# Second attention: the source of the compressed keys and values stored transposed, modulation rows on three 32-column tiles

## What was changed

The source of the compression keeps only even tokens of each stacked pair, and keeps them as (token modulo 8 pairs, group of 16 tokens), so that the 15 blocks of one step lie side by side; VectorE (keys) and ScalarE (values) write it in eight pieces of 64x128 in place of four of 64x512. The modulation product loads 32 columns per tile in place of 2 (the 30 others are later columns, or zeros at the end), which fills rows 0 to 95 of the bank; one ScalarE copy of 96 rows takes the place of three copies of 2 rows, and it stands before the exponentials of its step in place of after the copy of the turned ones.

```diff
-        cact = sb("cact", [P, 3 * KT])
+        cact = sb("cact", [P, 3 * KT + 30])
...
-        cmp_src = [ar(11296, 1280).rearrange("p (g n) -> p g n", g=5), ar(8192, 1280).rearrange("p (g n) -> p g n", g=5)]
+        cmp_src = [ar(o, 640).rearrange("p (g c a) -> p g c a", g=5, c=8) for o in (11296, 8192)]
...
+        def every_other(ap, first):
+
+            return ap[:, first:T:2].rearrange("p (a c) -> p c a", c=8)
...
                         if p:
-                            pe.wait_ge(s_rowc, 3 * p)
+                            pe.wait_ge(s_rowc, p)
+                    pair = cact[:, KT + 2 * k:KT + 2 * k + 32]
                     for x in range(3):
-                        mm = pe.matmul(psum[32 * x:32 * x + 2, 0, :], c2[:, k, :], ada2_step.w[x][:, k, :], start=(k == 0),
+                        mm = pe.matmul(psum[32 * x:32 * x + 32, 0, :], pair, ada2_step.w[x][:, k, :], start=(k == 0),
                                        stop=(k == KT - 1), skip_group_check=True)
                         if k == KT - 1:
-                            mm.then_inc(s_row, 1)
-                            freed[f"ada2.{3 * p + x}"] = (s_row, 3 * p + x + 1)
+                            freed[f"ada2.{3 * p + x}"] = (s_row, p + 1)
+                    if k == KT - 1:
+                        mm.then_inc(s_row, 1)
...
-                pe.wait_ge(s_rowc, 12)
+                pe.wait_ge(s_rowc, 4)
...
                             mm = pe.matmul(b[r:r + HD, 75 * cb:75 * cb + 75], w[:, j, P * cb + r:P * cb + r + HD],
-                                           cmp_src[n][:, :, 2 * j:2 * j + 16 * NCMP - 15:16],
+                                           cmp_src[n][:, :, j % 8, j // 8:j // 8 + NCMP],
...
                 for i in range(2):
-                    for x in range(2):
-                        ins = act.activation(cmp_src[1][HD * x:HD * x + HD, i:4:2, 0:T - x], b[HD * i:HD * i + HD, :, x:T],
-                                             ACT.Copy)
+                    for g in range(2):
+                        for x in range(2):
+                            ins = act.activation(cmp_src[1][HD * x:HD * x + HD, 2 * g + i], every_other(b[HD * i:HD * i + HD, g], x),
+                                                 ACT.Copy)
...
-                def row_copy(c):
-                    r = 32 * (c % 3)
-                    act.wait_ge(s_row, c + 1)
-                    act.activation(mod_rows[c // 3][r:r + 2, :], psum[r:r + 2, 0, :], ACT.Copy).then_inc(s_rowc, 1)
+                def rows_copy(p):
+                    act.wait_ge(s_row, p + 1)
+                    act.activation(mod_rows[p][0:96, :], psum[0:96, 0, :], ACT.Copy).then_inc(s_rowc, 1)
...
                 for s in range(n + 1):
+                    if kind == "nsa" and s >= 7 and (s % 6 == 1 or s == n):
+                        rows_copy((s - 2) // 6)
                     if s < n:
                         exponentials(s)
                     if s >= 1:
                         turned_copy(s - 1)
-                    if kind == "nsa" and s >= 7 and (s % 6 == 1 or s == n):
-                        for x in range(3):
-                            row_copy((s - 2) // 6 * 3 + x)
...
                 for i in range(2):
-                    for s in range(2):
-                        h = slice(HD * i, HD * i + HD)
-                        ins = tt(cmp_src[0][HD * s:HD * s + HD, i:4:2, 0:T - s], x[h, :, s:T], y[h, :, s:T], ALU.add)
+                    for g in range(2):
+                        for s in range(2):
+                            h = slice(HD * i, HD * i + HD)
+                            ins = tt(cmp_src[0][HD * s:HD * s + HD, 2 * g + i], every_other(x[h, g], s),
+                                     every_other(y[h, g], s), ALU.add)
...
+            V(dve.memset(cact[:, 3 * KT:3 * KT + 30], 0.0))
...
-                V(dve.memset(cmp_src[n][:, 4, :], 0.0))
-                V(dve.tensor_copy(cmp_src[n][:, 4, 0:32:2], pk(terms)))
+                V(dve.memset(cmp_src[n][:, 4, :, :], 0.0))
+                V(dve.tensor_copy(cmp_src[n][:, 4, :, 0:2], pk(terms).rearrange("p (a c) -> p c a", a=2)))
```

More of the change, by code:

```diff
@@ L897, in _ @@
             pe.wait_ge(consts, 1)
-            c2 = cact[:, KT:3 * KT].rearrange("p (k a) -> p k a", a=2)
             norm()
@@ L1330, in activate_c @@
                 co = OFF["c"][0]
-                act.activation(cact[:], pack[:, co:co + 3 * KT], ACT.Silu).then_inc(s_cact, 1)
+                act.activation(cact[:, 0:3 * KT], pack[:, co:co + 3 * KT], ACT.Silu).then_inc(s_cact, 1)
             def h_pairs(v):
```

## The program it belongs to

```python
def compress_blocks(x, blk_idx, pe, w1, w2):      # x: 256 tokens, 4 heads of 64
    n_cmp = blk_idx.shape[0]                      # 15 blocks of 32 tokens, one every 16
    xb = x[:, blk_idx] + pe[None, None, :, None, :]
    xb = jnp.transpose(xb, (0, 1, 3, 2, 4)).reshape(bsz, n_cmp, N_KV_HEADS, CMP_LEN * HEAD_DIM)
    return jax.nn.gelu(xb @ w1) @ w2              # w1: 2048 x 256
...
kc = compress_blocks(k_cmp, blk_idx, pe_k, w1_k, w2_k)
vc = compress_blocks(v_cmp, blk_idx, pe_v, w1_v, w2_v)
...
# second block: silu(c) and silu(c_ctx), two vectors of 1024, times a 1024 x 6144 matrix, plus a bias
```

## Baseline

| what | us |
|---|---|
| median of 3 runs | 2077.28 |
| profiled execution, span | 2080.4 |
| TensorE busy | 1938.5 (93%) |
| VectorE busy | 572.8 (28%) |
| ScalarE busy | 445.3 (21%) |
| share of TensorE in the chain that ended last | 74% |
| stretch 479.0 to 496.6 (compression, L1041): TensorE busy / VectorE / ScalarE | 17.52 / 0.59 / 2.60 |
| stretch 499 to 527 (query projection): TensorE busy / VectorE / ScalarE | 28.00 / 6.64 / 8.93 |
| stretch 537 to 560 (part of the attention): TensorE busy / VectorE / ScalarE, granted clock | 22.80 / 10.53 / 12.29, 0.81 |

### Its profile

The page is one execution under the profiler, slowest core; times in us unless marked ns, Lnnn a source line. Parts: engine busy times, 40 slices in busy tenths (PEclk is TensorE's granted clock), DMA queues, the critical chain, the costliest instruction groups (busy, mean ns, idle before and its releaser), DMA issues.

```text
span 2080.4 us, 70905 instructions
## 1 busy us (share of the span) xinstructions
PE 1938.5 (93%) x32806; PEld 1704.7 (82%) x32807; DVE 572.8 (28%) x1309; ACT 445.3 (21%) x886; POOL 24.7 (1%) x44
## 2 busy tenths in 40 slices
PE   7879999999999999999999999999999999778988
PEld 4668888888557899999999999999998787656666
DVE  2687733341452401000010101010104253411222
ACT  3351000042653211111111111111113422311112
POOL 0000000000010000000000000000000000000000
PEclk9999999999899899999999999999999989899999
DMA  9617878734464598998999999999995213385895
GB/s 399 234 64 283 348 312 330 287 121 162 192 247 190 204 384 346 390 391 354 423 398 422 403 422 400 422 399 423 404 423 214 81 42 121 131 354 242 339 411 238
DMA packets 68328, 621.58 MB, mean 299 GB/s; under 512 B 7584, under 2 KB 7840, under 8 KB 8480
## 3 DMA queue, kind: packets, MB, share of 16 engines
q1 hardware_dynamic: 64224, 566.80, 67.2%
q0 software_dynamic: 3456, 50.33, 5.9%
q10 hardware_dynamic: 576, 3.42, 0.4%
HBM read 619.47 MB, written 1.05 MB: 298 GB/s over the span
## 4 chain that ended last, share of the span: by engine, by line
PE 74%; DMA 17%; DVE 4%; ACT 3%; issue 1%; SPq 0%; DVEq 0%; POOL 0%; ACTq 0%; POOLq 0%
PE psum L754 28%; DMA ring<-in_moe_w_up 11%; PE psum L552 9%; DMA ring<-in_w_up 4%; PE psum L836 4%; PE psum L651 4%; PE psum L668 4%; PE psum L677 4%; PE psum L740 2%; PE psum L886 2%; PE psum L507 1%; PE psum L531 1%; PE psum L1272 1%; DMA ring<-in_w_ada.0 1%; PE psum L813 1%
## 5 line engine op out<-in xcount | busy, mean ns | idle before, releaser
L754 PE MATMUL psum<-uT,ring 128*64 128x80 f32 (+1 forms) x14336 | 545.6, 237 | 14.2 <-DMA ring<-in_moe_w_up 11.5
L754 PEld LDWEIGHTS psum<-uT,ring 128*64 128x64 f32 x14336 | 528.6, 137 | 26.9 <-DMA ring<-in_moe_w_up 18.3
L754 PE MATMUL psum<-arena,ring 128*64 128x80 f32 (+1 forms) x7168 | 270.5, 236 | 2.4 <-issue 1.9
L754 PEld LDWEIGHTS psum<-arena,ring 128*64 128x64 f32 x7168 | 264.8, 137 | 2.7 <-issue 2.1
L1859 DVE TENSOR_TENSOR arena<-arena,psum 128x288 f32<-128x288 f32 x56 | 25.4, 454 | 691.0 <-PE psum L754 691.0
L1459 ACT ACTIVATE arena<-psum 128x384 f32<-128x384 f32 x56 | 27.5, 490 | 662.5 <-PE psum L754 662.5
L836 PE MATMUL psum<-ring,uT 128*32 128x128 f32 x3584 | 110.7, 286 | 34.1 <-DMA ring<-in_w_up 19.0
L836 PEld LDWEIGHTS psum<-ring,uT 128*32 128x32 f32 x3584 | 104.8, 115 | 45.9 <-DMA ring<-in_w_up 20.5
L1690 DVE SCALAR_TENSOR_TENSOR arena<-ring,cact,arena 128x512 f32<-128x512 f32 x168 | 126.3, 752 | 5.7
L552 PE MATMUL psum<-uT,ring 128*128 128x256 f32 (+1 forms) x496 | 112.5, 388 | 11.2 <-ACT arena L1355 9.3
L552 PEld LDWEIGHTS psum<-uT,ring 128*128 128x128 f32 (+1 forms) x496 | 94.8, 193 | 27.6 <-issue 8.4
(11 more groups left out here) (432 smaller groups left out, 1817.1 us busy)
## 6 DMA issues: line engine op xcount, KB each, us to landing
ring<-in_moe_w_gate SPq DMA_DIRECT2D x112, 1024.0 KB, 9.4
ring<-in_moe_w_up SPq DMA_DIRECT2D x112, 1024.0 KB, 9.4
ring<-in_moe_w_down SPq DMA_DIRECT2D x112, 1024.0 KB, 10.6
ring<-in_w_ada.0 SPq DMA_DIRECT2D x12, 2048.0 KB, 17.3
ring<-in_w_ada.1 SPq DMA_DIRECT2D x12, 2048.0 KB, 14.0
ring<-in_w_ada SPq DMA_DIRECT2D x12, 2048.0 KB, 9.2
ring<-in_w_up SPq DMA_DIRECT2D x8, 2048.0 KB, 14.1
ring<-in_w_down SPq DMA_DIRECT2D x8, 2048.0 KB, 11.4
```

Source lines behind the costliest of these rows:

```text
L754: mm = pe.matmul(out(HD * hc), w[:, c0 + HD * hc:c0 + HD * hc + HD], x, skip_group_check=True, **kw)
```

## On the chip

The kernel now needs 0.92% less time.

The kernel after takes 2063.31 us, the median of 4 runs (2057.85 to 2065.09), beside 2078.04 us for the kernel before (4 runs, 2071.44 to 2086.72): 14.7 us less. The ratio on record is 0.9908, with a 95% interval of 0.9885 to 0.9932, that is 14 to 24 us less; the plain quotient of the two medians, 0.9929, lies inside it. The profiled execution has a span of 2056.0 us, against 2080.4 us before, so the two traces lie 24.4 us apart, at the far end of what the times allow. The text comes back to that.

A forecast was written before the change was run, and what follows sets the result against it. The prediction took TensorE to set the pace where the change acts. Gains of 7.7 us in the compression and 4 us in the attention made 11.7, rounded to 11: 2066 us, 2057 to 2074 us for 8 times in 10.

The forecast's parts named there:

- The compression, foreseen at 7.7 us: Compression: with runs of 15 neighbouring columns its 256 matmuls take some 38 ns instead of 68 ns, a gain of 7.7 us.
- the strided reading: Compression matmuls: about half of their 17.5 us is reading columns at a stride, not the weights or the columns.
- The smaller writes: Compression source: eight smaller writes on VectorE and ScalarE finish before TensorE needs them and cost nothing.
- The attention, foreseen at 4 us: Attention: one copy ahead of the exponentials removes TensorE's 1.9 us stands before the modulation product, gaining 4 of 5.8 us.
- The next wait on the exponentials: Attention: TensorE's following wait takes back part of the removed stands, so 4 us of 5.8 are counted.
- the 32 columns: Modulation product: 32 weight columns should not change its 192 matmuls, 34.2 us, which already overlap three at a time.
- both gains: Whole kernel: the MoE's loads go by TensorE's progress, so 7.7 and 4 us should both reach the end.

## Review

### Why the prediction was right, and which term was too small

**The main cause.** The gain has two parts of about the same size. With the transposed source alone the kernel took 2070.08 us against 2081.02 (ratio 0.9950, 0.9931 to 0.9969); with the modulation rows alone 2069.60 us (ratio 0.9943, 0.9923 to 0.9962); with both 2063.31 us against 2078.04 (ratio 0.9908, 0.9885 to 0.9932). The product of the two, 0.9893, lies inside the last interval. The first part is the reading of the moving operand (the columns that stream past the weights) in the compression, whose matmuls fell from 17.5 to 8.8 us. The second is three stands of TensorE in the attention, in which it waited for ScalarE's copies of the modulation rows before the next chunks, and which cost their own 1.92 us each and about as much again in clock; with the modulation rows alone the attention fell from 108.1 to 96.4 us.

**The compression, foreseen at 7.7 us, gave 8.4 us in the trace.** The step, that the strided reading and not the weights or the columns made up half of the time, was right: 256 records of matmuls of 75 columns at a stride of 16 floats (64 bytes) took 17.5 us, 68 ns apiece, although records with the same weights and 80 neighbouring columns took 38 ns elsewhere in the kernel. With runs of 15 neighbours they take 34 ns, and the way from the compression to the query projection falls from 19.93 to 11.57 us. (With the source alone it was 12.15 us, a gain of 7.8, because TensorE stopped for 0.95 us inside the compression in place of 0.37; the last section comes to these stops.) That neighbours matter is also what the Trainium skill says (SBUF — State Buffer, in the section "Door 1: The DMA port swizzle"): SBUF is read in lines of 16 bytes, four floats, and each access that crosses to a new line pays a penalty. The trace agrees in direction, 68 against 34 ns; strides between 1 and 16 floats were not run.

**The smaller writes cost nothing, as foreseen.** VectorE needs 8 x 372 ns = 3.0 us in place of 4 x 685 ns = 2.7 us, ScalarE 8 x 272 ns = 2.2 us in place of 4 x 590 ns = 2.4 us, and TensorE waits for neither.

**The attention, foreseen at 4 us, gave about 12 us.** This is the step that was mis-sized: "TensorE loses its 1.9 us stand. The next wait on the exponentials takes part of that back, so I count 4 us of 5.8." The stand was counted, and what follows it was not; nor did the next wait take anything back that the traces show, as 11.7 us went with the modulation rows alone and 12.6 with the whole change at 2 weight columns, both with the start of the attention at the same clock as before. Before, TensorE stood 1.92 us at each of three places, and behind them its granted clock was at 1.2 GHz for 3.4, 6.7 and 3.4 us. In a stretch where TensorE sets the pace, nearly half of that time is lost (before, six modulation records took 1.88 us at the lower clock and 1.03 us at the full one): as an estimate, 13.5 / 2 = 6.7 us. The stands took 5.8 us more. The table of the profile before gave the clock of a part of the attention, 0.81 from 537 to 560 us, and the prediction did not ask why. That fall lies at the start of the attention, before 546 us; the ones behind the stands lie later, where the prediction had read no clock.

One sum fits all eight traces. Take from each attention its stands or filler, and half of the time at the lower clock (each clock read from the stretches of its trace):

| kernel | attention, us | lower clock at the start, us | lower clock behind the stands, us | stands or filler, us | what is left, us |
|---|---|---|---|---|---|
| before | 108.1 | 13.8 | 13.5 | 5.8 | 88.7 |
| source alone | 108.3 | 10.3 | 16.8 | 5.8 | 88.9 |
| whole change, three late copies | 110.1 | 13.7 | 16.8 | 5.8 | 89.1 |
| whole change, three late copies, stands filled | 103.8 | 3.4 | 0 | 11.6 | 90.5 |
| whole change, one late copy | 98.6 | 13.8 | 0 | 2.1 | 89.6 |
| rows alone | 96.4 | 13.7 | 0 | 0 | 89.6 |
| whole change, 2 weight columns | 95.5 | 13.7 | 0 | 0 | 88.7 |
| whole change | 92.0 | 3.4 | 0 | 0 | 90.3 |

The last column stays within 2 us while the attention varies by 18. The stands of 1.92 us are followed by the lower clock in every trace that has them, nine of nine; stands of 0.69 us, or 3.85 us of dummy matmuls in their place, are not. The length of a stand does not settle it alone: with three late copies TensorE also stopped for 1.87 us inside the compression, and there the granted clock stayed at 1.00 to the end of the query projection. What sets the two places apart was not tried. That waits between bursts of matmuls throw TensorE back to its lower clock is what the Trainium skill describes (TensorE: Matmul & The Clock Gate, "HAM oscillation — how this bites in real kernels"). The trace agrees that waits can do it, and shows it for shorter ones: the waits in the page's example are of 3 to 5 us for a DMA, and here 1.92 us of waiting for ScalarE had 3.4 to 6.7 us at 1.2 GHz behind each.

**Of the change's three steps in the modulation, one carries the gain.** With 2 weight columns in place of 32 the kernel took 2060.09 us (ratio 0.9903), so the 32 columns do nothing for TensorE that the times can tell, as foreseen; they only fill the rows between the results. With the one copy put back behind the other ScalarE work it took 2061.13 us (ratio 0.9908), so its place is worth little: stands of 0.69 us are left, 2.1 us in all. With three copies in that place it took 2073.60 us (ratio 0.9964). Three copies of 2 rows take 1.79 us, one copy of 96 rows 0.58 us: it is the number of copies that made the stand long.

**The total came out right although one term was 8 us too small.** Foreseen were 11.7 us, rounded to 11, and so 2066 us with a range of 2057 to 2074; measured were 2063.31, 14.7 us less by the medians of four executions each. By the traces the two parts are worth 8.4 and about 12 us, and the ratio of 0.9908 is about 19 us. That the total lay 2.7 us from the forecast is thus in part luck: single executions of the kernel before went from 2071.44 to 2086.72 us, and the range was wide enough for the missing 8 us. That both gains would reach the end, because the loads of the MoE go by TensorE's progress, held: the kernel after is 23.1 us ahead where the attention ends (617.23 against 640.33 us) and 24.4 us at the end.

These 24.4 us between the two traces hold something that is not the change's. The stretch at the lower clock at the start of the attention was 13.8 us in the one execution and 3.4 us in the other, worth about (13.8 - 3.4) / 2 = 5.2 us; without it 19.2 us are left, as by the ratio. With the rows alone, or with 2 columns, it was 13.7 us again. Why it differs from one execution to the next stays open.

### What to carry to other kernels

When a TensorE-bound stretch has short stands in it, read the granted clock of the microseconds behind each stand before pricing it: here a stand of 1.92 us in the attention cost about as much again, and one of 0.69 us only itself. ScalarE's copies out of psum cost the same for 96 rows as for 2 here (0.58 and 0.60 us, 512 columns each), so results that lie 32 rows apart can go out in one copy in the time of one. Compare ns per matmul with a line of the same weights and neighbouring columns: a strided moving operand shows itself there at once, and here the engines that write the operand mended it without TensorE waiting for them.

### What the runs showed of the hardware that was not expected

A copy of 96 rows of 512 floats out of psum takes 0.58 us on ScalarE, and three copies of 2 rows 1.79 us together, 0.60 us each.

With the shorter matmuls TensorE stops once inside the compression, at the same instruction (behind the 169th of 256 records) in all six traces where it reads neighbours, for 0.4 to 1.9 us: the profile gives "issue" as the reason, that is, nothing that it shows. In the whole change it is 0.37 us, with 2 weight columns 1.66 us and with three late copies 1.87 us (timelines of the last two):

```profile
489.99 3.08 PE L1046 MATMUL psum<-arena,ring 128*64 128x75 f32 x87 [1.66 <-issue]
...
491.24 3.08 PE L1045 MATMUL psum<-arena,ring 128*64 128x75 f32 x87 [1.87 <-issue]
```

In each of the six a transfer of 16 KB on the queue that carries instructions ends 1.3 to 1.5 us before TensorE goes on: at 485.12 us against 486.50 in the whole change, at 488.65 against 489.99 with 2 weight columns, at 489.72 against 491.24 with three late copies. The kernel before has this transfer too (it ends at 484.99 us), and TensorE does not stop there. That fits a wait for the next instructions, which the shorter matmuls reach sooner, but no run tried it.
